# Router logits in four column quarters and their waits, neighbourhood values in pairs, the latent reciprocal one job later

## The diff under test

Neighbourhood values: two heads at a time, at the second head's last job, their eight matmuls alternating; four row buffers instead of two, the two new ones in regions that are free in this stage. Latent stage: scores ahead of the late transposes on PE, rounds ahead of the late evictions on ACT, and DVE's reciprocal of job i - 1 instead of i. Router: weights padded from 8 to 32 columns, chunk k into column quarter k % 4, so that bank 2 holds four partial sums of 8 logits; a matmul by `SEL` (eight columns, a one for each quarter) sums and turns them; the low row parts on GpSimd, one after the other; constant matmuls on PE after the logits, after the turned logits and after the counts.

```diff
-            "router": np.ascontiguousarray(w.reshape(8, 128, 8).transpose(1, 0, 2).reshape(128, 64)),
+            "router": np.pad(w.reshape(8, 128, 8).transpose(1, 0, 2), ((0, 0), (0, 0), (0, 24))).reshape(128, 256),
...
-        self.na = na = Heads("na", [sc[:, 6168 + 512 * i:6680 + 512 * i] for i in range(4)], [XN[:, i, :] for i in range(2)],
-                             [(i,) for i in range(3)], [(3,), (4,)], 3, late=1)
+        self.na = na = Heads("na", [sc[:, 6168 + 512 * i:6680 + 512 * i] for i in range(4)],
+                             [XN[:, 0, :], XN[:, 1, :], self.ht[:, 0:1024], self.acc[:, 0:1024]],
+                             [(i,) for i in range(3)], [(3,), (4,)], 3, late=1, pair=True)
...
-        self.RWL, self.RW = sc[:, 0:64], v3(sc[:, 0:64], 8)
+        self.RWL, self.RW = sc[:, 0:256], v3(sc[:, 0:256], 8)
+        self.SEL = sc[:, 15528:15536]
...
-        self.LT = self.GE[1][0:8, :]
+        self.LT = self.GE[1]
...
+    if A.pair:
+        if j.head % 2:
+            pe_pair_values(p, A, j.head)
+        return
...
+def pe_pair_values(p, A, head):
+
+    pair = A.heads[head - 1], A.heads[head]
+    for q in A.of[head - 1] + A.of[head]:
+        p.pe.wait_ge(*p.at("pt" + A.side(A.jobs[q].nth), A.tag, A.jobs[q].nth))
+    if pair[0].opens:
+        for g in range(pair[0].group):
+            if group_bank(A, g) == pair[0].bank:
+                p.pe.wait_ge(*p.at("o" + A.side(g), A.tag, g))
+    n = len(pair[0].v)
+    for kb in range(n):
+        for h in pair:
+            ins = p.pe.e.matmul(p.bank[h.bank][h.r0:h.r0 + h.v[kb].shape[1], 0:256], h.v[kb], h.pt[:, kb, :],
+                                start=(kb == 0), stop=(kb == n - 1))
+            if kb == n - 1:
+                ins.then_inc(*p.sig("values", A.tag, h.index))
...
-    if j.head >= 2:
-        E.wait_ge(*p.at("values", A.tag, j.head - 2))
+    if j.head >= len(A.PT):
+        E.wait_ge(*p.at("values", A.tag, j.head - len(A.PT)))
...
-def dve_round(p, A, one, two, end):
+def dve_round(p, A, one, two, end, over=None):
...
-    if one is not None:
-        dve_over(p, A, one)
+    if over is None:
+        over = one
+    if over is not None and 0 <= over < len(A.jobs):
+        dve_over(p, A, over)
...
     for i, one, two, end in steps(p.mla):
+        if i == 8:
+            for turn in LATE.values():
+                p.pe.wait_ge(*latent_at(p, turn))
+        if one is not None:
+            pe_scores(p, p.mla, one)
         if i in LATE:
...
-        if i in (8, 9):
-            for turn in LATE.values():
-                p.pe.wait_ge(*latent_at(p, turn))
-        pe_round(p, p.mla, one, two, end)
+        pe_round(p, p.mla, None, two, end)
...
-        dve_round(p, p.mla, one, two, end)
+        dve_round(p, p.mla, one, two, end, i - 1)
...
     for i, one, two, end in steps(p.mla):
+        act_round(p, p.mla, one, two, end)
         if i in LATE:
             put_latent(p, p.act, "A", LATE[i])
-        act_round(p, p.mla, one, two, end)
...
-        ins = e.matmul(p.bank[2][0:8, 0:256], p.RW[:, k, :], p.HT[:, k, :], start=(k == 0), stop=(k == 7))
+        g = 32 * (k % 4)
+        ins = e.matmul(p.bank[2][g:g + 32, 0:256], p.RW[:, k, :], p.HT[:, k, :], start=(k < 4), stop=(k >= 4))
     ins.then_inc(*p.sig("logits"))
+    pe_constants(p, 6, (256,))
+    p.pe.wait_ge(*p.at("select"))
     p.pe.wait_ge(*p.at("turnedlogits"))
     for b in range(2):
-        ins = e.transpose(p.bank[3][:, 8 * b:8 * b + 8], p.LT[:, 128 * b:128 * b + 128], p.IDENT[0:8, 0:8])
+        ins = e.matmul(p.bank[3][:, 8 * b:8 * b + 8], p.LT[:, 128 * b:128 * b + 128], p.SEL, start=True, stop=True)
     ins.then_inc(*p.sig("logitsT"))
+    pe_constants(p, 6, (512, 512, 256))
     p.pe.wait_ge(*p.at("chosen"))
...
     e.matmul(ps[:, 0:8], p.ONES, p.MASK[:, 1, :], start=False, stop=True).then_inc(*p.sig("counts"))
+    pe_constants(p, 6, (512,))
...
+    e.tensor_reduce(p.SEL, p.IDENT.rearrange("p (g n) -> p n g", g=4)[:, 0:8, :], X_AXIS, ALU.add).then_inc(*p.sig("select"))
     V.wait_ge(*p.at("logits"))
-    e.tensor_copy(p.LT, p.bank[2][0:8, 0:256]).then_inc(*p.sig("turnedlogits"))
+    e.tensor_copy(p.LT, p.bank[2][:, 0:256]).then_inc(*p.sig("turnedlogits"))
...
-def dve_rows_parts(p):
-    p.dve.wait_ge(*p.at("tp", "n7", 3))
+def pool_rows_parts(p):
+    p.pool.wait_ge(*p.at("tp", "n7", 3))
     for b in range(2):
-        p.dve.wait_ge(*p.at("rowhigh", "n7", b))
+        p.pool.wait_ge(*p.at("rowhigh", "n7", b))
         xn = p.XN[:, b, :]
-        p.dve.e.tensor_tensor(p.r(xn), xn, p.r(p.XNH[:, b, :]), ALU.subtract).then_inc(*p.sig("rowlow", "n7", b))
+        p.pool.e.tensor_tensor(p.r(xn), xn, p.r(p.XNH[:, b, :]), ALU.subtract).then_inc(*p.sig("rowrest", "n7", b))
+        p.pool.wait_ge(*p.at("rowrest", "n7", b))
...
-            p.pe.wait_ge(*p.at("rowlow", "n7", 1))
+            p.pe.wait_ge(*p.at("rowrest", "n7", 1))
...
```

More of the change, by code:

```diff
@@ L233 @@
     "dve_once": ("condcopy", "posf", "vecs", "maskb", "latents", "lamsum", "shorts", "subln", "filterset", "ctxn",
-                 "edges", "second", "chosen", "placed", "flag", "turnedlogits"),
+                 "edges", "second", "select", "chosen", "placed", "flag", "turnedlogits"),
     "act_once": ("silu", "latsq", "lamexp", "ctxsq", "secondexp", "keysA"),
@@ L561, in stages @@
         self.SKIP = [KVC[:, o, 0:512] for o in range(2)]
-        self.na = na = Heads("na", [sc[:, 6168 + 512 * i:6680 + 512 * i] for i in range(4)], [XN[:, i, :] for i in range(2)],
-                             [(i,) for i in range(3)], [(3,), (4,)], 3, late=1)
+        self.na = na = Heads("na", [sc[:, 6168 + 512 * i:6680 + 512 * i] for i in range(4)],
+                             [XN[:, 0, :], XN[:, 1, :], self.ht[:, 0:1024], self.acc[:, 0:1024]],
+                             [(i,) for i in range(3)], [(3,), (4,)], 3, late=1, pair=True)
         for h in range(16):
-            pt = v3(na.PT[h % 2], 4)
+            pt = v3(na.PT[h % 4], 4)
             r0 = 32 * (h % 4)
@@ L589, in stages @@
         self.HBE = [sc[:, 16112:18160], sc[:, 18160:20208], self.ht, self.acc]
-        self.RWL, self.RW = sc[:, 0:64], v3(sc[:, 0:64], 8)
-        self.BR = sc[:, 64:72]
+        self.RWL, self.RW = sc[:, 0:256], v3(sc[:, 0:256], 8)
+        self.BR = sc[:, 256:264]
+        self.SEL = sc[:, 15528:15536]
         self.HS = [[v3(sc[:, 1024 * (2 * i + j):1024 * (2 * i + j) + 1024], 8) for j in range(2)] for i in range(2)]
@@ L638, with __init__ @@
 class Heads:
-    def __init__(self, tag, P, PT, s_banks, t_banks, depth, DG=(), late=0):
+    def __init__(self, tag, P, PT, s_banks, t_banks, depth, DG=(), late=0, pair=False):
         self.tag, self.P, self.PT, self.s_banks, self.t_banks, self.depth = tag, P, PT, s_banks, t_banks, depth
-        self.DG, self.late = DG, late
+        self.DG, self.late, self.pair = DG, late, pair
         self.jobs, self.heads, self.groups, self.turned = [], [], 0, []
@@ L3509, in dve_program @@
     dve_modulated(p, 7)
-    dve_rows_parts(p)
     dve_router(p)
@@ L3523, in pool_program @@
     pool_added(p, 6)
+    pool_rows_parts(p)
 def more_sp(p):
```

## The program it belongs to

```python
# layer 1, even_mixer: latent attention, 8 heads, causal, over 256 keys
q = rms_norm(einsum(rms_norm(c_q), w_uq)); k = concat([k_nope, k_rope]); q, k = rope(q), rope(k)
o_a = softmax(causal(q @ k.T * scale)) @ v_a

# layer 3, second block: neighbourhood attention, 16 heads of 32, 256 own + 256 context keys
logits = concat([q @ k.T * scale + bias, q @ k_ctx.T * scale])
o = softmax(logits) @ concat([v, v_ctx])        # 512 keys a query

# layer 4, second block: mixture of 8 experts, two a token
logits = h @ w_router + b_router
top_val, top_idx = top_k(logits, 2); top_w = softmax(top_val)
out = sum over e of gate[e] * ((silu(h @ w1[e]) * (h @ w3[e])) @ w2[e])
```

## Where the time went without the edit

| | us |
|---|---|
| median of three runs | 2419.49 |
| lowest, highest | 2415.57, 2422.61 |
| the profiled execution | 2422.61 |
| its span, first to last instruction | 2421.1 |

### One profiled run, no edit

One profiled execution on the slowest core, in us unless ns is written; L12 is line 12 of the kernel. 1 busy time (PEld: TensorE's weight loads), 2 busy tenths in 40 slices (PEclk: granted clock), 3 DMA queues, 4 the chain that ended last, 5 costly groups with the idle time before them and its releaser, 6 DMA issues.

```text
span 2421.1 us, 27385 instructions
## 1 busy us (share of the span) xinstructions
PE 2335.0 (96%) x10949; PEld 1754.2 (72%) x10949; DVE 1805.4 (75%) x2024; ACT 1227.8 (51%) x1436; POOL 413.4 (17%) x447
## 2 busy tenths in 40 slices
PE   6987999999999999999999999999999999999998
PEld 2455897545599877455997578878887888788886
DVE  4855787687588854565665278888888888889897
ACT  1142653223255321233443277677777676777775
POOL 1243570134166010461320000000000000000000
PEclk9999999998999999899999999999999999999999
DMA  8632568651647874114665369999998999899995
GB/s 329 247 153 87 226 257 314 219 196 68 217 175 278 324 293 183 52 70 184 230 248 206 130 228 353 361 328 359 357 361 324 365 354 360 329 364 351 368 351 217
DMA packets 49462, 630.36 MB, mean 260 GB/s; under 512 B 7455, under 2 KB 8048, under 8 KB 11632
## 3 DMA queue, kind: packets, MB, share of 16 engines
q1 hardware_dynamic: 44192, 618.81, 67.9%
q10 hardware_dynamic: 2752, 6.99, 0.8%
q0 software_dynamic: 2384, 2.73, 0.3%
HBM read 624.83 MB, written 3.67 MB: 260 GB/s over the span
## 4 chain that ended last, share of the span: by engine, by line
PE 83%; DVE 9%; ACT 3%; DMA 2%; issue 2%; POOL 1%; SPq 0%; ACTq 0%; DVEq 0%
PE psum L1196 19%; PE psum L1197 19%; PE psum L1198 19%; PE psum L1062 5%; PE psum L1091 4%; PE psum L2613 3%; DVE sbuf L725 2%; PE psum L1280 2%; DVE ring_r L1191 2%; PE psum L1231 1%; PE psum L2616 1%; PE psum L3233 1%; DMA ring<-in_t_ada 1%; PE psum L2274 1%; DMA ring<-in_t_moe 1%
## 5 line engine op out<-in xcount | busy, mean ns | idle before, releaser
L1197 PE MATMUL psum<-ring_r,sc_r 128*128 128x512 f32 x1688 | 665.1, 394 | 0.0
L1191 DVE TENSOR_TENSOR ring_r<-ring,sbuf_r 128x2048 fp32r<-128x2048 f32 (+1 forms) x287 | 539.0, 1884 | 139.7 <-ACT sbuf_r L1182 138.1
L1182 ACT CAST sbuf_r<-ring 128x2048 fp32r<-128x2048 f32 (+1 forms) x287 | 446.4, 1558 | 314.8 <-PE psum L1198 256.8
L1191 DVE TENSOR_TENSOR ring_r<-ring,sc_r 128x2048 fp32r<-128x2048 f32 (+1 forms) x243 | 475.6, 1967 | 109.4 <-ACT sc_r L1182 108.6
L1182 ACT CAST sc_r<-ring 128x2048 fp32r<-128x2048 f32 (+1 forms) x243 | 398.6, 1644 | 243.8 <-PE psum L1198 216.0
L1196 PE MATMUL psum<-sbuf_r,sc_r 128*128 128x512 f32 (+1 forms) x1148 | 425.6, 371 | 3.6 <-DVE ring_r L1191 3.2
L1197 PEld LDWEIGHTS psum<-ring_r,sc_r 128*128 128x128 f32 x1688 | 316.9, 188 | 72.0 <-issue 1.4
L725 DVE SCALAR_TENSOR_TENSOR sbuf<-ring,sbuf 128x512 f32<-128x512 f32 x405 | 333.6, 831 | 14.1 <-DMA ring<-in_t_ada 8.5
L1198 PE MATMUL psum<-sbuf_r,sc_r 128*128 128x512 f32 x860 | 339.7, 395 | 0.0
L1196 PE MATMUL psum<-sc_r 128*128 128x512 f32 x828 | 331.1, 400 | 0.1
L1198 PE MATMUL psum<-sc_r 128*128 128x512 f32 x828 | 324.3, 392 | 0.0
(11 more groups left out here) (365 smaller groups left out, 2815.5 us busy)
## 6 DMA issues: line engine op xcount, KB each, us to landing
ring<-in_t_moe SPq DMA_DIRECT2D x168, 2048.0 KB, 7.9
ring<-in_t_ada SPq DMA_DIRECT2D x48, 2048.0 KB, 8.9
ring<-in_t_mlp SPq DMA_DIRECT2D x32, 2048.0 KB, 8.2
ring<-in_t_win SPq DMA_DIRECT2D x17, 2048.0 KB, 9.0
ring<-in_t_ffn SPq DMA_DIRECT2D x16, 2048.0 KB, 7.8
ring<-in_t_out SPq DMA_DIRECT2D x7, 2048.0 KB, 8.8
ring<-in_t_bias SPq DMA_DIRECT2D x2, 2048.0 KB, 8.3
spectra<-sc POOLq DMA_DIRECT2D x5, 512.0 KB, 3.7
```

The costliest lines, as they stand in the source:

```text
L1182: p.act.e.copy(p.r(hi), src).then_inc(*p.sig("high", st.tag, n))
L1191: p.dve.e.tensor_tensor(p.r(src), src, p.r(hi), ALU.subtract).then_inc(*p.sig("lowp", st.tag, n))
L1197: e.matmul(out, l[0], r[1], start=False, stop=False)
```

## On the chip

New time over old: 0.9926, so faster.

The changed kernel takes 2399.53 us (median of 6 runs, 2397.53 to 2402.22) beside 2416.48 us for the kernel before (6 runs): ratio 0.9926, 95% interval 0.9913 to 0.9939. Measured once more in another series (the last experiment) it took 2403.01 beside 2417.78, ratio 0.9941 [0.9927, 0.9955]. So it is faster by 15 to 17 us, where 19.9 were summed up. The profiled execution took 2402.22 us with a span of 2400.6.

What follows compares the result with a forecast made beforehand. PE was taken to bound the kernel (83% of the chain). Pairs 12.9, latent stage 3.5 and router 3.5 sum to 19.9 us, off the 2419.5 median giving 2399.6, stated as 2400; range 2392 to 2417.

Steps and rivals of the forecast that it cites:

- Pairs, 12.9: Neighbourhood stage: two heads' value matmuls overlap in two column quarters, gaining 1.61 us a pair, eight pairs, 12.9 us.
- first alone, seven overlapped steps, last alone, nine steps: Neighbourhood pair: instructions start in order, so 16 take nine steps of 0.23 us, 2.07 us instead of 3.68.
- full overlap: Neighbourhood stage, best case: a pair costs one head's 1.84 us, leaving PE's period at 11.2 us.
- Rival 1: Quarters don't overlap, the array takes instructions one by one; only latents and router gain, 5.7 us, 2414; chance 0.22.
- rival 2: Alternating quarters uncovers each weight load, 0.11 us a load; 10 us slower, 2430; chance 0.06.
- Latent stage, 3.5: Later reciprocal removes DVE's waits for ACT's exponential: 4.0 us gained less 0.5 at the tail, 3.5 us.
- The nine steps from 202.60: Latent stage, max at 202.60 to last job's max at 220.68: eight waits of 0.50 us saved, 4.0 us.
- The tail: Latent stage's end: the last job's reciprocal comes later behind queued DVE work; loss between 0 and 1.65, taken as 0.5 us.
- Router, 3.5: Router: gather starts 1.7 us sooner and runs 1.75 us shorter, 3.5 us with overlap, 2.2 without.
- since DVE has only small operations then: Router: reason for taking GpSimd's median subtraction time, 5.9 us in all, done at 1400.3, before the gather.
- the second term: Router: constants keep PE at the 2.4 GHz level, so the gather's instructions run faster; 1.75 us of 2.26 taken.
- rival 3: Overlap holds but a cover fails (GpSimd late, constants at half clock, latents holding PE): about 2405; chance included in overlap's 0.72.

Runs made afterwards that it cites:

- the last experiment: The changed kernel measured again unaltered, in the same series as a kernel with three further edits: 2403.01 us, ratio 0.9941 to the kernel before.
- the probe: Changed kernel plus, at its start, timed groups of float32 matmuls on PE and GpSimd subtractions over DVE operations: one quarter 3.64 us, two in turn 1.92.

## Review

### Why the prediction held, and where not

2400 was forecast, within 2392 to 2417; 2399.5 and 2403.0 came. The range holds it, but that it lies within a us of the first is luck: the forecast took 19.9 us off a median of 2419.49, and beside the changed kernel the kernel before had 2416.48, so 2.9 us of missing gain were made up by a base that lies 3.0 lower. Of the terms one failed and the others were larger or offset.

**Pairs, 12.9: right by two errors.** The overlap is there. The step that failed is "first alone, seven overlapped steps, last alone, nine steps": the pair takes 1.85 us, eight steps, not 2.07, and the period is 11.20, the value that I had given for full overlap. The picture behind the nine steps, instructions that start in order (so says the section on the kernel before), is wrong too for PE and different quarters: the probe shows two quarters' instructions starting in pairs 0.01 us apart, and with the heads one after the other some start ahead of their turn. At 1.85 a pair eight pairs would give 14.6. What I had not counted is the clock at the stage's head and end: 4.8 us lost in three slow pieces after, 1.8 + 1.65 before. 14.6 - 4.8 + 3.4 = 13.2 against 12.9 measured; the rest lies in shorter pieces, which this count leaves out. Which pieces are slow changes from trace to trace: traces of other kernels with the same code for this stage take 104.08 to 107.48 us, a gain of 11.2 to 14.6. That DVE would not become the bound is right: PE waited for nothing in the loop.

**Rival 1 and rival 2 are out.** No pair takes 3.7 us. Nor did alternation uncover the weight loads: at 16 loads a pair the probe's two quarters take 1.92 us. The rule of the Trainium skill (TensorE: Matmul & The Clock Gate, Part 3), loads overlap only for another row group, does not hold for these loads, which use all rows; the measurement decides.

**Latent stage, 3.5: mechanism right, mis-sized.** The nine steps from 202.60 gave 18.08 - 13.29 = 4.8 instead of 4.0: in these rows an instruction behind a wait starts after the end of the one before, and without the wait 0.08 us ahead of that end, so a step saves 0.61 where the wait was 0.53. The first jobs, counted as nothing, gave 0.2 to 1.4 in the two traces of the changed kernel, and would have given 2.5 without the new order. The tail cost 0.8 instead of 0.5.

**Router, 3.5: wrong, -0.1.** The first steps hold: the logits end in 1.65 us (the last column sets the end, not nine steps), the copy is right behind them. The turn by `SEL` cost more than the 0.1 put down: from DVE's copy to its bias addition 1.19 us instead of 0.79. What failed is the cover, "since DVE has only small operations then". I asked whether DVE would slow GpSimd down; it went the other way, and the size of DVE's operations did not matter but their operands. GpSimd's price itself was about right (4.8 us for 5.9). The hold of 2.6 us then took most of the second term with it: PE idle for 3.1 us, the clock at 0.50, the gather at 5.80 where the kernel before took 6.45. Only the hold is firm: in five more traces with the changed router PE waits the same 3.1 us, and the gather takes 4.99 to 6.56. What the router's constants are worth no run here separates. This is rival 3, a cover that fails, by another way than those that it names.

**Sum.** The neighbourhood term was met, the latent one 1.9 us too small, the router's 3.6 too large: 18.1 in the stretches for 19.9. In the range's best case the latent stage stands with 4.5 where its own paragraph ends at 5; that moves the bound by half a us.

### What to carry to other kernels

Float32 matmuls with 32 or 64 output columns took half of their time when neighbours in PE's queue wrote different column quarters or halves (1.92 and 1.95 us for 3.64); alternate them in the queue, since head by head they keep half of the gain. Don't lay a GpSimd subtraction under a chain of small DVE steps on SBUF: a step with two SBUF operands is held until GpSimd's running instruction ends, however small it is; pieces in DVE's own waits cost less. After a stage is shortened, read the granted clock around the waits that are left: constants in three of them took 5.1 to 8.5 us out of the neighbourhood stretch in one trace and 2.4 to 5.8 in another, beside the traces with the same code but without them. Compare traces of equal code first: in this stretch they lie 3.4 us apart.

### What the runs showed that I had not expected

- A GpSimd subtraction holds not only DVE operations with two SBUF operands (up to 2.00 us for 0.17) but also a 24-column multiplication by a constant (1.31 us) and a copy from SBUF to SBUF (1.43 us). The reductions and the additions with a PSUM operand under it went on at 0.17 to 0.18.
- Four quarters in turn give 1.07 us where one gives 3.64, and PE also overlaps four matmuls of one quarter with four of the next in part (2.81), by starting the second quarter's first instruction with the first quarter's fifth.
- The granted clock fell to 0.78 in a window in which PE was busy without a break (1066 to 1071 us of the changed kernel), and did not in the same place of the second trace (3.60 us for that piece). Such a slow piece inside the loop, 4.49 to 4.93 us, stands in six of the eleven traces whose pairs alternate and in none of the three others. After the same 1.3 us of idle PE ahead of the gather the clock stayed at 1.00 in two kernels and fell in a third. Why is open; no run here varied it alone.
